# Attention with a rotary branch: sums of squares first, one rate for all tiles, transposes two turns later

### What is the reference?

```python
def rms_norm(x, g):
    y = x * lax.rsqrt(jnp.mean(x * x, axis=-1, keepdims=True) + RMS_EPS)
    return y * g

for l in range(DEPTH):                       # DEPTH = 2
    u = rms_norm(h, ln_mix[l])
    (aq, ak, av, bq, bk, bv, cq, ck, cv, dq, dzf, dzb, di, dg, gz) = split_in(u @ w_in[l])
    y_a = windowed_sink_attention(aq, ak, av, attn_sink[l], bias_a)
    y_b = axial_rope_attention(rms_norm(bq, qk_norm_q[l]),   # per head of 64, 4 query heads
                               rms_norm(bk, qk_norm_k[l]),   # 2 key heads
                               bv, row, col, key_ok)         # rotates q and k, then softmax attention
    y_c = differential_attention(cq, ck, cv, lam, bias_c, key_ok, diff_subnorm[l], lam_init)
    y_d = hgrn2_bidirectional(dq, dzf, dzb, di, dg, ...)
    gate = sigmoid(gz)
    h = h + (sum of gate[n] * (y_n @ w_branch[l, n])) @ w_out[l]
    u = rms_norm(h, ln_ffn[l])
    h = h + (silu(u @ w_ffn_gate[l]) * (u @ w_ffn_up[l])) @ w_ffn_down[l]
```

### Which lines change?

The rotary branch gives 11 units to the list instead of five. Three units hold the sums of squares of all five tiles (VectorE). One holds the reciprocal square root of all sums at once (ScalarE, a logarithm and an exponential over 30 columns instead of five pairs over six). Then come seven units in which tile `i` is scaled and rotated (VectorE) and tile `i - 2` is transposed by PE and copied to `bT`. Squares and rotations of the tiles use the same work area as before.

```diff
+def rope_units():
+    for i in range(0, NT, 2):
+        yield [("rope_sum", x) for x in range(i, min(i + 2, NT))]
+    yield [("rope_rate", None)]
+    for i in range(NT + 2):
+        yield ([("rope_turn", i - 2)] if i >= 2 else []) + ([("rope", i)] if i < NT else [])
...
-        yield from alternate(kind_units("a", l), ([("rope", i)] for i in range(NT)))
+        yield from alternate(kind_units("a", l), rope_units())
...
+def rope_sum_vector(k, m, i):
+    ve, rows = k.ve, TOK[i][1]
+    x = m["tok"][0:rows, i, BQ:AV].rearrange("p (h d) -> p h d", h=6)
+    square = m["rope_work"][:, 0:2, :, :, :].rearrange("p w h a d -> p (w h a d)").rearrange("p (h d) -> p h d", h=6)
+    if i == 0:
+        ve.memset(m["rope_stats"][:, 0, :], 1.0).then_inc(*k.up("rope_summed"))
+    ve.wait_ge(*k.now("rope_summed"))
+    ve.tensor_tensor(square[0:rows], x, x, ALU.mult).then_inc(*k.up("rope_squared", m["l"], i))
+    ve.wait_ge(*k.at("rope_squared", m["l"], i))
+    ve.tensor_reduce(m["rope_stats"][0:rows, i, :], square[0:rows], AX, ALU.add).then_inc(*k.up("rope_summed", m["l"], i))
+
+def rope_rate_scalar(k, m):
+    ac, l = k.ac, m["l"]
+    stats = m["rope_stats"][:, :, :].rearrange("p i h -> p (i h)")
+    ac.wait_ge(*k.at("rope_summed", l, NT - 1))
+    ac.activation(stats, stats, ACT.Ln, scale=1.0 / HD, bias=k.eps).then_inc(*k.up("rope_log", l))
+    ac.wait_ge(*k.at("rope_log", l))
+    ac.activation(stats, stats, ACT.Exp, scale=-0.5).then_inc(*k.up("rope_rate", l))
+
 def rope_vector(k, m, i):
...
     ve.wait_ge(*k.now("roped"))
-    group_norm_vector(k, ("rope", l, i), x, 6, HD, m["rope_stats"][0:rows, i, :], square[0:rows, :, :], None, 1.0)
+    ve.wait_ge(*k.at("rope_rate", l))
+    ve.tensor_tensor(x, x, spread(m["rope_stats"][0:rows, i, :], 2, HD), ALU.mult).then_inc(*k.up("roped", l, "normed", i))
     for a, b, name in ((0, 4, "gain_q"), (4, 6, "gain_k")):
-        ve.wait_ge(*k.at("group_norm", ("rope", l, i), "normed"))
+        ve.wait_ge(*k.at("roped", l, "normed", i))
...
+def rope_turn_vector(k, m, i):
     if i % 2 == 0:
-        key = (l, "b", "rope", i)
-        ve.wait_ge(*k.full(key))
-        ve.tensor_copy(*rope_copy(k, m, i)).then_inc(*k.read(key))
+        key = (m["l"], "b", "rope", i)
+        k.ve.wait_ge(*k.full(key))
+        k.ve.tensor_copy(*rope_copy(k, m, i)).then_inc(*k.read(key))
...
-def rope_scalar(k, m, i):
-    rows = TOK[i][1]
-    group_norm_scalar(k, ("rope", m["l"], i), HD, m["rope_stats"][0:rows, i, :])
+def rope_turn_scalar(k, m, i):
     if i % 2:
...
-def rope_tensor(k, m, i):
+def rope_turn_tensor(k, m, i):
...
```

More of the change, by code:

```diff
@@ L1421, in rope_vector @@
     work = m["rope_work"]
-    square = work[:, 0:2, :, :, :].rearrange("p w h a d -> p (w h a d)").rearrange("p (h d) -> p h d", h=6)
     ve.wait_ge(*k.now("roped"))
-    group_norm_vector(k, ("rope", l, i), x, 6, HD, m["rope_stats"][0:rows, i, :], square[0:rows, :, :], None, 1.0)
+    ve.wait_ge(*k.at("rope_rate", l))
+    ve.tensor_tensor(x, x, spread(m["rope_stats"][0:rows, i, :], 2, HD), ALU.mult).then_inc(*k.up("roped", l, "normed", i))
     for a, b, name in ((0, 4, "gain_q"), (4, 6, "gain_k")):
-        ve.wait_ge(*k.at("group_norm", ("rope", l, i), "normed"))
+        ve.wait_ge(*k.at("roped", l, "normed", i))
         ve.tensor_tensor(x[:, a:b, :], x[:, a:b, :], spread(c[name][0:rows, l, :], 1, b - a), ALU.mult).then_inc(*k.up("roped"))
@@ L1524, in attention_tensor @@
             values_tensor(k, m, a, *where)
-        elif name == "rope":
-            rope_tensor(k, m, kind)
+        elif name == "rope_turn":
+            rope_turn_tensor(k, m, kind)
         elif name == "turn_branch":
@@ L1547, in attention_vector @@
             values_vector(k, m, a, *where)
+        elif name == "rope_sum":
+            rope_sum_vector(k, m, kind)
         elif name == "rope":
             rope_vector(k, m, kind)
+        elif name == "rope_turn":
+            rope_turn_vector(k, m, kind)
         elif name == "sub_norm":
@@ L1575, in attention_scalar @@
             values_scalar(k, m, a, *where)
-        elif name == "rope":
-            rope_scalar(k, m, kind)
+        elif name == "rope_rate":
+            rope_rate_scalar(k, m)
+        elif name == "rope_turn":
+            rope_turn_scalar(k, m, kind)
         elif name == "sub_norm":
```

### What did one profiled run look like?

One profiled execution on the slowest core, in us unless ns is written; L12 is line 12 of the kernel. 1 busy time (PEld: TensorE's weight loads), 2 busy tenths in 40 slices (PEclk: granted clock), 3 DMA queues, 4 the chain that ended last, 5 costly groups with the idle time before them and its releaser, 6 DMA issues.

```text
span 4590.6 us, 53497 instructions
## 1 busy us (share of the span) xinstructions
PE 3914.2 (85%) x22187; PEld 3284.5 (72%) x22187; DVE 1551.8 (34%) x2608; ACT 1318.9 (29%) x2270; POOL 1291.4 (28%) x1171
## 2 busy tenths in 40 slices
PE   5689877969999868986967999779998979797998
PEld 5467676858997757776966998557667774676777
DVE  1343324542430133323642330334334321224641
ACT  2222322242221222233233222233334320323222
POOL 2110112144553311112124554012222220433553
PEclk9777778979999977788988999878898879898999
DMA  5011111152342301111133443100010002231232
GB/s 177 21 42 35 34 49 44 53 155 78 125 143 74 102 28 42 42 35 56 63 106 108 138 138 101 61 19 20 21 34 19 10 14 66 82 98 55 92 92 83
DMA packets 140904, 316.18 MB, mean 69 GB/s; under 512 B 47990, under 2 KB 59638, under 8 KB 140406
## 3 DMA queue, kind: packets, MB, share of 16 engines
q1 hardware_dynamic: 122160, 278.72, 19.6%
q10 hardware_dynamic: 18502, 34.04, 2.2%
HBM read 285.59 MB, written 31.43 MB: 69 GB/s over the span
## 4 chain that ended last, share of the span: by engine, by line
PE 72%; DVE 12%; ACT 5%; POOL 3%; DMA 3%; issue 3%; ACTq 1%; SPq 1%; DVEq 0%; POOLq 0%
PE psum L219 69%; PE psum L222 3%; DVE conv L234 2%; DMA weights<-in_stream 1%; POOL weights_lo L228 1%; ACTq L255 1%; DVE head_conv L234 1%; POOL uT_lo L228 1%; ACT weights_hi L225 1%; ACT L225 1%; ACT score_ab L225 1%; SPq L255 1%; DVE tail L228 1%; DVE score_c L234 1%; DMA gate<-scratch_gate 0%
## 5 line engine op out<-in xcount | busy, mean ns | idle before, releaser
L228 POOL TENSOR_TENSOR weights_lo<-weights,weights_hi 128x1024 fp32r<-128x1024 f32 (+1 forms) x422 | 905.8, 2148 | 2337.2 <-ACT weights_hi L225 2337.2
L219 PE MATMUL psum<-uT_hi,weights_hi 128*128 128x264 f32 (+1 forms) x2816 | 872.6, 310 | 62.5 <-POOL weights_lo L228 30.0
L219 PE MATMUL psum<-uT_hi,weights_lo 128*128 128x264 f32 (+1 forms) x2816 | 853.0, 303 | 0.0
L219 PE MATMUL psum<-uT_lo,weights_hi 128*128 128x264 f32 (+1 forms) x2816 | 851.0, 302 | 0.0
L225 ACT ACTIVATE weights_hi<-weights 128x1024 fp32r<-128x1024 f32 (+1 forms) x422 | 404.5, 959 | 1114.3 <-PE psum L219 770.9
L219 PEld LDWEIGHTS psum<-uT_hi,weights_hi 128*128 128x128 f32 x2816 | 592.8, 210 | 98.2 <-issue 53.5
L219 PEld LDWEIGHTS psum<-uT_hi,weights_lo 128*128 128x128 f32 x2816 | 591.8, 210 | 0.0
L219 PEld LDWEIGHTS psum<-uT_lo,weights_hi 128*128 128x128 f32 x2816 | 590.4, 210 | 0.0
L219 PE MATMUL psum<-hT,weights 128*128 128x512 f32 (+1 forms) x736 | 267.2, 522 | 3.7 <-issue 3.3
L219 PE MATMUL psum<-weights_hi,middle_hi 128*128 128x512 f32 (+1 forms) x572 | 226.2, 395 | 9.7 <-POOL middle_lo L228 9.7
L219 PEld LDWEIGHTS psum<-hT,weights 128*128 128x128 f32 x736 | 140.7, 194 | 121.4 <-issue 114.5
(11 more groups left out here) (422 smaller groups left out, 6902.7 us busy)
## 6 DMA issues: line engine op xcount, KB each, us to landing
weights<-in_stream SPq DMA_DIRECT2D x443, 512.0 KB, 3.6
scratch_gate<-yT SPq DMA_DIRECT2D x32, 264.0 KB, 2.1
gate<-scratch_gate SPq DMA_DIRECT2D x32, 264.0 KB, 3.5
weights<-in_stream SPq DMA_DIRECT2D x64, 128.0 KB, 3.0
scratch_gate<-yT SPq DMA_DIRECT2D x32, 256.0 KB, 2.1
gate<-scratch_gate SPq DMA_DIRECT2D x32, 256.0 KB, 3.5
scratch<-scratch_row ACTq DMA_DIRECT2D x8, 528.0 KB, 11.4
scratch_h<-h ACTq DMA_DIRECT2D x8, 512.0 KB, 4.6
```

What stands on the lines that cost most here:

```text
L219: return self.engine.matmul(*a, **k) if self.engine else SILENT
L228: return self.engine.tensor_tensor(*a, **k) if self.engine else SILENT
```

### How long did it take before?

| | before |
|---|---|
| time, median of 3 | 4594.48 us (4579.97 to 4595.73) |
| profiled execution | 4592.09 us, span 4590.6 us |
| mean granted TensorE clock | 0.877 |
| PE busy | 3914.2 us (85%) |
| VectorE busy | 1551.8 us (34%) |
| ScalarE busy | 1318.9 us (29%) |
| GpSimd busy | 1291.4 us (28%) |
| chain that ended last | PE 72%, VectorE 12%, ScalarE 5%, GpSimd 3%, DMA 3%, issue 3% |

### Did it help?

The kernel now needs 0.84% less time.

| | before | after |
|---|---|---|
| time, median (7 runs each) | 4594.48 us (4578.41 to 4598.57) | 4553.23 us (4540.16 to 4567.98) |
| ratio | | 0.9916, 95% interval 0.9896 to 0.9936 |
| span of the profiled execution | 4590.6 us | 4551.7 us |
| mean granted clock | 0.877 | 0.881 |

By the ratio the change makes the kernel about 0.84% faster; the medians differ by 41 us and the two profiled spans by 38.9 us.

The account below looks back on a forecast made before the run. TensorE was held at each layer's attention start by rotary transposes queued behind VectorE's rotation. Removing 66.8 us, less 20 and 10, plus 12 for clock, gives about 49 us off 4594.5: 4546 us, range 4515 to 4578.

Parts of the forecast that it names:

- the 49 us of the sum: Whole kernel: 66.8 - 20 - 10 + 12, about 49 us off 4594.5 us.
- Removed: 66.8 us: Rotary part of both layers' attention: TensorE's waits on the rotated tile, 66.8 us in all, can nearly all go.
- 20 us for score evictions: Both layers: score evictions stand behind squares and rotations in VectorE's queue; an estimated 20 us put back, with four score banks.
- 10 us for a longer tail: End of the windowed and rotary stream: six more units leave more rotary-attention units alone, waiting on ScalarE; 10 us allowed.
- Clock: forecast 12 us: Rotary stretches of attention: a denser TensorE should be granted a better clock; about 12 us gained.
- The rival that the prediction named: VectorE's queue holds score banks as long as transposes did; longer tail costs 20 us per layer; near 4610 us; no own chance.

### Why was the prediction right, and which of its terms were not?

**The cause of the gain holds.** PE's in-order queue held each rotary tile's transposes right behind its rotation, and PE stood still 66.8 us in ten waits. With the transposes two units later these waits are zero, and the kernel takes 4553.2 us instead of 4594.5 (ratio 0.9916). With the delay alone, each tile keeping its own rate, it takes 4541.3 us (0.9892, 0.9841 to 0.9943), so the delay is the main cause of the outcome: it takes PE's waits on the rotated tile from 66.8 us to zero. With the delay undone and the single rate kept, it takes 4571.3 us (0.9945): the single rate shortens each wait (23.7 us stay of 66.8), but once PE no longer stands there it adds nothing that can be measured.

**The result, some 41 us, is near the 49 us of the sum, but the terms behind the first were mis-sized, partly against each other.** Removed: 66.8 us, as forecast. Put back as waits: forecast 20 us for score evictions and 10 us for a longer tail, measured 45.0 us of PE's idle time in the two attentions. Clock: forecast 12 us, measured 26.7 us less busy time for the same matmuls. Lost outside the attention: forecast nothing, measured 9.6 us. 66.8 - 45.0 + 26.7 - 9.6 = 38.9 us, the difference of the two profiled spans. That the sum came near the result is in part luck: 24.6 us more was lost than forecast, and 14.7 us more came from the clock. The split is also that of one pair of profiles, and runs of the changed kernel differ by 27.8 us among themselves. With the delay alone, 32.0 us came back as waits and 12.7 us came from the clock, close to the 30 and 12 of the forecast. The rival that the prediction named, with the banks held as long as before and 20 us more per layer for the tail, would by its own terms end near 4635 us, not 4610.

**The reason given for the 20 us was wrong.** It was to be VectorE's queue, with score evictions behind squares and rotations. Without the gains and the rotation, 26.8 us of VectorE's work less, the changed kernel takes 4548.3 us, not told apart from 4553.2, and PE's idle time falls by only 8.3 of the 45 us. And no score matmul of the changed kernel waits for an eviction by VectorE (with the delay alone they wait 9.7 us). The largest part of what came back, 24.3 of 45.0 us, is at the end of the differential branch's softmax chain: PE's transposes wait 52.9 us for the combined weights, against 28.6 before. Without the four combining operations of each group that wait is 17.5 us and the kernel takes 4497.0 us. VectorE's queue has a part in it, but by another way than forecast: in 11 of the 13 waits the exponentials were ready 6 us or more before PE came, and in seven of these VectorE reached the combination right behind an eviction or a copy that had itself waited for PE. That PE gets there sooner than before because it no longer stops at the rotary tiles is how I read the two traces; no run slowed PE, or moved the combination forward, to show it.

**The 10 us for the lone tail do not show in the time.** The kernel before, with six empty units that push the windowed and rotary stream back by as much, takes 4598.7 us, ratio 1.0001 (0.9982 to 1.0019). The waits on ScalarE that the term was taken from grew by 5.3 us in the changed kernel (26.5 to 31.8). But in the profile with the empty units PE idles 22.6 us more than before, and is busy 12.9 us less. So the new order of turns may be behind part of the 45.0 us; no run took it out of the changed kernel.

**The clock gave more than was allowed, and not in step with the waits.** The 12 us were to come from a denser TensorE. Before, PE was busy 53% of the first layer's rotary part at a granted clock of 0.62, between its two levels of 1.2 and 2.4 GHz; after, 86% at 0.82. Over the whole attention the clock went from 0.74 to 0.77 and from 0.77 to 0.79, and the busy time for the same matmuls from 753.5 to 726.8 us. But over the runs the busy time does not follow the idle time. With the delay undone and the single rate kept, PE idled 2.9 us less and was busy 29.0 us less; with the delay alone 34.8 and 12.7; with the six empty units it idled 22.6 us more and was still busy 12.9 us less. What sets the clock's share stays open.

In the kernel before, one long wait shows both rates of the gate projections' matmuls (timeline, second layer):

```profile
1679.19 0.28 PE L219 MATMUL psum<-uT_hi,weights_lo 128*128 128x256 f32 x1
...
1687.39 0.88 PE L222 MATMUL psum<-ident,tok 128*128 128x128 f32 x3 [7.80 <-DVE tok L228]
...
1695.29 0.41 PE L219 MATMUL psum<-uT_hi,weights_lo 128*128 128x256 f32 x1
```

Ahead of the wait they start 0.12 us apart, behind it 0.21 us, until 1699 us. The Trainium skill, "TensorE: Matmul & The Clock Gate", section "HAM oscillation — how this bites in real kernels", describes a kernel whose short bursts of matmuls start at the lower clock because PE waits between them; this stretch of the trace agrees. A wait is not the only thing in front of the lower rate: in the changed kernel projections start 0.21 us apart from 1672.85 us on, right behind 16 score matmuls over 32 rows and with no wait of PE in front of them.

**Open:** the stages that the change doesn't touch took 9.6 us longer, 6.4 us of it between the two attentions with PE busy 4.7 us longer for the same work. In the profiles of the other runs the same stages took from 2.9 us less to 21.5 us more than before, so 9.6 us may be no more than what they vary by; the runs here don't settle it.

### What carries over to other kernels?

When an in-order engine stands still at an operand, move its use behind other work that is ready before shortening the chain that makes the operand; here the first was worth the whole gain and the second nothing on top of it. Expect a good part of such a gain to come back at other waits (45.0 of 66.8 us here, 32.0 with the delay alone). More than half came back at the chain that was already the second wait of the attention before (28.6 us). There, look at where the last operations of the chain stand in their engine's queue, and not only at how long the chain is. Count the busy time as well as the idle time, and do not take one from the other: with the delay, the single rate or both, busy time fell by 12.7 to 29.0 us, and not in step with the waits.

### What did the runs show of the hardware that was not expected?

VectorE's operations now and then take two microseconds longer when they meet GpSimd's splitting of weights; in the two attentions of the changed kernel at least five do, and each ends just after the GpSimd operation that it met. In the changed kernel the difference and the sum that end a tile's rotation, 0.63 us together for the other tiles, took 2.66 us beside it (timeline):

```profile
203.13 2.47 POOL L228 TENSOR_TENSOR weights_lo<-weights,weights_hi 128x1024 fp32r<-128x1024 f32 x1 [8.78 <-ACT weights_hi L225]
...
203.43 2.66 DVE L228 TENSOR_TENSOR tok<-yT 128x192 f32<-128x192 f32 x2
```

The Trainium skill, "GPSIMD Engine Reference", section "8. Key points", says that GpSimd shares its SBUF interfaces with VectorE and that the two contend when VectorE's instruction has two SBUF inputs or runs in a 2-port mode. The difference and the sum have two SBUF inputs, and the trace agrees, with the two engines ending close together (205.60 and 206.09 us). Two SBUF tensors are not needed for it: a scaling of `score_c` with one took 2.48 us instead of 0.54 at 179.60 us, beside a GpSimd operation from 179.36 to 181.80. It was not tried by a run of its own. On VectorE's side this is 2 us on a queue on which PE waited next: the transposes at 208.96 us came after 5.24 us of idle time.
